# Linear attention: the block products of seven levels and the diagonal in a compact tile

### What does this kernel compute?

```python
b = jnp.cumsum(g_, axis=2)                                  # log decay, per key feature
o_inter = jnp.einsum('bhtk,bhkv->bhtv', q_ * jnp.exp(b), state)
diff = b[:, :, :, None, :] - b[:, :, None, :, :]
decay = jnp.where(causal, jnp.exp(jnp.minimum(diff, 0.0)), 0.0)
att = jnp.einsum('bhtk,bhsk,bhtsk->bhts', q_, k_, decay)    # t >= s only
o_intra = jnp.einsum('bhts,bhsv->bhtv', att, v_)
```

### Which lines change?

Level 0 multiplies 64 keys by 64 queries of each chunk and head; level 1 two blocks of 32 by 32. Levels 2 to 6 multiply each run of 32 tokens by its own odd halves only (16 columns), and the diagonal each run of 32 by itself; the four runs of a chunk go to the four partition quarters of a bank. A level's products now fill one bank (level 0: two). Levels 0 and 1 are copied straight into `g_att`; the others go by one masked copy each into a compact tile `g_ac`, which is spread into `g_att` by four copies after the diagonal. `g_ac` is cleared by a second memset. Waits are recounted.

```diff
+GB = 32
+        g_ac = at("g_ac", [P, TT, H4, GB], F32, o_A + 25088)
...
                 def level(lv):
                     pe.wait_ge(gs["Z"], lv + 1)
-                    for pair in range(2):
-                        m = 2 * lv + pair
-                        if m >= 3:
-                            pe.wait_ge(gs["ev"], 2 * m - 4)
-                        for c in (2 * pair, 2 * pair + 1):
-                            for h in range(H4):
-                                z = g_z[lv % 2][:, h, c * P:(c + 1) * P]
-                                odd = z.rearrange("p (n two e) -> p n two e", two=2, e=P >> (lv + 1))[:, :, 1, :]
-                                to = c % 2 * 2 * P + h * P // 2
-                                mm = nc.tensor.matmul(bank[5 + m % 3][:, to:to + P // 2], z, odd, start=True, stop=True)
+                    m = lv + 1 if lv else 0
+                    if m >= 3:
+                        pe.wait_ge(gs["ev"], m - 2)
+                    for c in range(TT):
+                        for h in range(H4):
+                            z, n = g_z[lv % 2][:, h, c * P:(c + 1) * P], c * H4 + h
+                            if lv == 0:
+                                to = n % 8 * 64
+                                mm = nc.tensor.matmul(bank[5 + c // 2][0:64, to:to + 64], z[:, 0:64], z[:, 64:P],
+                                                      start=True, stop=True)
+                            elif lv == 1:
+                                for b in (0, 64):
+                                    mm = nc.tensor.matmul(bank[7][b:b + GB, n * GB:(n + 1) * GB], z[:, b:b + GB],
+                                                          z[:, b + GB:b + 2 * GB], start=True, stop=True)
+                            else:
+                                for b in range(0, P, GB):
+                                    odd = z[:, b:b + GB].rearrange("p (n two e) -> p n two e", two=2, e=P >> (lv + 1))[:, :, 1, :]
+                                    mm = nc.tensor.matmul(bank[5 + m % 3][b:b + GB, n * GB // 2:(n + 1) * GB // 2],
+                                                          z[:, b:b + GB], odd, start=True, stop=True)
...
                 def diagonal():
+                    pe.wait_ge(gs["ev"], LEVELS - 1)
                     for c in range(TT):
                         for h in range(H4):
-                            mm = nc.tensor.matmul(bank[5 + m % 3][:, h * P:(h + 1) * P], g_k[:, h, cols], g_q[:, h, cols],
+                            for b in range(0, P, GB):
+                                cols = slice(c * P + b, c * P + b + GB)
+                                mm = nc.tensor.matmul(bank[7][b:b + GB, n * GB:(n + 1) * GB], g_k[:, h, cols], g_q[:, h, cols],
...
                 def place(lv):
+                    if lv == 0:
+                        for m in range(2):
+                            dve.wait_ge(gs["mm"], m + 1)
+                            V.tensor_copy(g_att[0:64, 2 * m:2 * m + 2, :, 64:P].rearrange("p c h t -> p (c h) t"),
+                                          bank[5 + m][0:64, :].rearrange("p (q t) -> p q t", t=64)).then_inc(gs["ev"], 1)
+                        return
...
+                    if lv == 1:
+                        for b in (0, 64):
+                            ins = V.tensor_copy(g_att[b:b + GB, :, :, b + GB:b + 2 * GB].rearrange("p c h t -> p (c h) t"),
+                                                products[b:b + GB, :].rearrange("p (q t) -> p q t", t=GB))
+                        ins.then_inc(gs["ev"], 1)
+                        return
...
-                        V.copy_predicated(to, mask, products).then_inc(gs["ev"], 1)
+                    V.copy_predicated(to, mask, products).then_inc(gs["ev"], 1)
+
+                def spread():
+                    dve.wait_ge(gs["ev"], LEVELS + 2)
+                    for b in range(0, P, GB):
+                        ins = V.tensor_copy(g_att[b:b + GB, :, :, b:b + GB].rearrange("p c h t -> p (c h) t"),
+                                            g_ac[b:b + GB, :, :, :].rearrange("p c h t -> p (c h) t"))
+                    ins.then_inc(gs["ev"], 1)
...
                 V.memset(g_att[:, :, :, :], 0.0)
+                V.memset(g_ac[:, :, :, :], 0.0)
...
                 V.tensor_tensor(g_z[1][:, :, :], g_z[1][:, :, :], g_k[:, :, :], ALU.mult).then_inc(gs["kd"], 1)
+                spread()
                 evac(18)
```

More of the change, by code:

```diff
@@ L117, in constants @@
     lv = np.zeros((P, 8, P))
-    for n in range(LEVELS):
+    key, token = np.arange(P)[:, None] % GB, np.arange(GB)[None, :]
+    for n in range(2, LEVELS):
         h = P >> (n + 1)
-        lv[:, n] = (a // (2 * h) == b // (2 * h)) & ((a // h) % 2 == 0) & ((b // h) % 2 == 1)
-    lv[:, 7] = a == b
+        level = (key // (2 * h) == token // (2 * h)) & ((key // h) % 2 == 0) & ((token // h) % 2 == 1)
+        lv[:, n, 0:GB // 2] = level[:, (np.arange(GB) // h) % 2 == 1]
+    lv[:, 7, 0:GB] = key == token
     masks = np.concatenate([lv, np.where(b <= a, 0.0, NEG)[:, None], np.where(a < b, 0.0, NEG)[:, None]], axis=1)
@@ new lines, in level @@
+                    if m >= 3:
[16 more added lines that the diff above has]
+                                                          z[:, b:b + GB], odd, start=True, stop=True)
+                        if lv == 0 and c % 2:
+                            mm.then_inc(gs["mm"], 1)
@@ L604, in level @@
+                    if lv:
                         mm.then_inc(gs["mm"], 1)
                 def diagonal():
+                    pe.wait_ge(gs["ev"], LEVELS - 1)
                     for c in range(TT):
-                        m = 2 * LEVELS + c
-                        pe.wait_ge(gs["ev"], 2 * m - 4 if c < 3 else 4 * LEVELS + 1)
                         for h in range(H4):
-                            cols = slice(c * P, (c + 1) * P)
-                            mm = nc.tensor.matmul(bank[5 + m % 3][:, h * P:(h + 1) * P], g_k[:, h, cols], g_q[:, h, cols],
-                                                  start=True, stop=True)
@@ L615, in diagonal @@
-                        mm.then_inc(gs["mm"], 1)
+                            n = c * H4 + h
+                            for b in range(0, P, GB):
+                                cols = slice(c * P + b, c * P + b + GB)
+                                mm = nc.tensor.matmul(bank[7][b:b + GB, n * GB:(n + 1) * GB], g_k[:, h, cols], g_q[:, h, cols],
+                                                      start=True, stop=True)
+                    mm.then_inc(gs["mm"], 1)
                 def v_turn(f):
@@ L625, in end_keys @@
                     pe.wait_ge(gs["evac"], 16)
-                    pe.wait_ge(gs["ev"], 8 * TT)
+                    pe.wait_ge(gs["ev"], LEVELS + 2)
                     for c, b in enumerate((2, 3, 6)):
@@ L638, in outputs @@
                         pe.wait_ge(gs["qd"], 1)
+                        pe.wait_ge(gs["ev"], LEVELS + 3)
                     for hp in range(2):
@@ L1257, in gla @@
                         v_copy(lv - 1)
-                act.wait_ge(gs["mm"], 2 * LEVELS)
+                act.wait_ge(gs["mm"], LEVELS + 1)
                 nc.scalar.activation(g_z[0][:, :, :], g_b[:, :, :], ACT.Exp).then_inc(gs["E"], 1)
@@ L1781, in exponents @@
                     if lv >= 2:
-                        dve.wait_ge(gs["mm"], 2 * (lv - 1))
+                        dve.wait_ge(gs["mm"], lv)
                     V.tensor_tensor(z[:, :, 1, :], b[:, :, 1, :], ref, ALU.subtract)
@@ L1792, in place @@
                 def place(lv):
-                    mask = masks_bf[:, lv:lv + 1, :].bitcast(U16).broadcast_to([P, H4, P])
-                    if lv < LEVELS:
[L1796 to L1811, removed]
-                        V.copy_predicated(to, mask, products).then_inc(gs["ev"], 1)
@@ new lines, in place @@
+                    if lv == 0:
[4 more added lines that the diff above has]
+                        return
+                    m = lv + 1
+                    dve.wait_ge(gs["mm"], m + 1)
+                    products = bank[5 + m % 3]
@@ new lines, in place @@
+                    if lv == 1:
[4 more added lines that the diff above has]
+                        return
+                    if lv > 2:
+                        dve.wait_ge(gs["ev"], lv + 1)
+                    to = g_ac[:, :, :, :].rearrange("p c h t -> p (c h) t")
@@ new lines, in place @@
+                    if lv < LEVELS:
+                        e = P >> (lv + 1)
+                        to = to.rearrange("p q (n two e) -> p q n two e", two=2, e=e)[:, :, :, 1, :]
+                        products = products[:, 0:8 * GB].rearrange("p (q n e) -> p q n e", q=16, e=e)
+                        mask = masks_bf[:, lv:lv + 1, 0:GB // 2].bitcast(U16).broadcast_to([P, 16, GB // 2])\
+                            .rearrange("p q (n e) -> p q n e", e=e)
+                    else:
+                        products = products[:, :].rearrange("p (q t) -> p q t", q=16)
```

(3 more changed lines are left out.)

### Where does the old version spend its time?

One profiled execution on the slowest core, in us unless ns is written; L12 is line 12 of the kernel. 1 busy time (PEld: TensorE's weight loads), 2 busy tenths in 40 slices (PEclk: granted clock), 3 DMA queues, 4 the chain that ended last, 5 costly groups with the idle time before them and its releaser, 6 DMA issues.

```text
span 2870.8 us, 38439 instructions
## 1 busy us (share of the span) xinstructions
PE 2826.8 (98%) x13860; PEld 2278.6 (79%) x13860; DVE 1346.0 (47%) x1980; ACT 809.7 (28%) x1477; POOL 2038.8 (71%) x2346
## 2 busy tenths in 40 slices
PE   9999999999999999999999999999999999999998
PEld 7888888878756888887777778888877777888887
DVE  3854666035576466613764453232065444623201
ACT  2242222023476222201434432110043444211101
POOL 6748989779635688877845577777786455877774
PEclk9999999999999999999999999999999999999999
DMA  4112222223200233222221222232222122222222
GB/s 156 61 49 92 99 97 95 95 91 116 81 2 2 74 97 100 96 95 95 82 67 59 67 88 96 95 99 99 95 92 78 59 67 73 90 99 97 95 95 95
DMA packets 66360, 242.54 MB, mean 84 GB/s; under 512 B 7488, under 2 KB 7616, under 8 KB 66240
## 3 DMA queue, kind: packets, MB, share of 16 engines
q1 hardware_dynamic: 66240, 240.95, 25.2%
HBM read 238.82 MB, written 2.10 MB: 84 GB/s over the span
## 4 chain that ended last, share of the span: by engine, by line
PE 90%; DVE 6%; POOL 2%; issue 1%; ACT 1%; DMA 0%; SPq 0%; DVEq 0%; ACTq 0%
PE bank L488 26%; PE bank L490 26%; PE bank L489 26%; POOL w_lo L464 1%; PE bank L912 1%; PE bank L837 1%; PE bank L1090 1%; PE bank L854 1%; DVE ss L1669 1%; PE bank L603 1%; PE bank L1005 1%; DVE XL L1657 1%; PE bank L1048 1%; PE bank L1061 1%; PE bank L986 1%
## 5 line engine op out<-in xcount | busy, mean ns | idle before, releaser
L464 POOL TENSOR_TENSOR w_lo<-w_raw,w_hi 128x256 fp32r<-128x256 f32 x1784 | 1482.5, 862 | 35.8
L461 POOL CAST w_hi<-w_raw 128x1024 fp32r<-128x1024 f32 x446 | 488.6, 1096 | 686.3 <-DMA w_raw<-weights_dram 685.6
L488 PE MATMUL bank<-XH,w_hi 128*128 128x512 f32 x2416 | 958.1, 397 | 9.0 <-DVE XL L1657 4.3
L490 PE MATMUL bank<-XH,w_lo 128*128 128x512 f32 x2416 | 942.4, 390 | 0.0
L489 PE MATMUL bank<-XL,w_hi 128*128 128x512 f32 x2416 | 941.9, 390 | 0.0
L488 PEld LDWEIGHTS bank<-XH,w_hi 128*128 128x128 f32 x2416 | 454.4, 188 | 113.6 <-issue 10.1
L490 PEld LDWEIGHTS bank<-XH,w_lo 128*128 128x128 f32 x2416 | 454.1, 188 | 96.4
L489 PEld LDWEIGHTS bank<-XL,w_hi 128*128 128x128 f32 x2416 | 454.7, 188 | 93.8 <-issue 2.6
L1680 DVE TENSOR_TENSOR X<-X,bank 128x512 f32<-128x512 f32 x64 | 43.8, 684 | 512.6 <-PE bank L490 512.3
L490 PE MATMUL bank<-hid_h,w_lo 128*128 (+1 forms) x704 | 273.9, 389 | 0.0
L488 PE MATMUL bank<-hid_h,w_hi 128*128 (+1 forms) x704 | 273.9, 389 | 0.0
(11 more groups left out here) (348 smaller groups left out, 3374.7 us busy)
## 6 DMA issues: line engine op xcount, KB each, us to landing
w_raw<-weights_dram SPq DMA_DIRECT2D x446, 512.0 KB, 3.4
x_tok<-x_dram SPq DMA_DIRECT2D x4, 512.0 KB, 5.7
out_dram<-y_tok SPq DMA_DIRECT2D x4, 512.0 KB, 4.0
const_sb<-consts_dram SPq DMA_DIRECT2D x1, 834.0 KB, 11.6
par_sb<-params_dram SPq DMA_DIRECT2D x1, 665.0 KB, 10.0
masks_in<-masks_dram SPq DMA_DIRECT2D x1, 640.0 KB, 12.6
y_gain<-gain_out_dram SPq DMA_DIRECT2D x1, 512.0 KB, 6.1
const_sb<-consts_dram SPq DMA_DIRECT2D x1, 129.0 KB, 2.1
```

Source lines behind the costliest of these rows:

```text
L461: nc.gpsimd.tensor_copy(w_hi[s][:, :, :], w_raw[s][:, :, :]).then_inc(s_hi, 1)
L464: ins = nc.gpsimd.tensor_tensor(w_lo[s][:, rows, :], w_raw[s][:, rows, :], w_hi[s][:, rows, :].bitcast(F32), ALU.subtract)
L488: nc.tensor.matmul(out_ap, w_hi[slot][:, j, :], xh, start=start, stop=False)
L490: return nc.tensor.matmul(out_ap, w_lo[slot][:, j, :], xh, start=False, stop=stop)
```

### How fast was the old version?

| | |
|---|---|
| time, median of 3 runs | 2874.49 us (2873.88 to 2876.15) |
| the profiled execution's own time | 2872.57 us |
| its span | 2870.8 us |
| TensorE multiplies busy | 2826.8 us (98%) |
| TensorE weight loads busy | 2278.6 us (79%) |
| VectorE busy | 1346.0 us (47%) |
| ScalarE busy | 809.7 us (28%) |
| GpSimd busy | 2038.8 us (71%) |
| granted TensorE clock, mean | 0.997 |
| chain that ended last | PE 90%, DVE 6%, POOL 2% |

### Faster or slower?

New time over old: 0.9961, so close to no change.

| | before | after |
|---|---|---|
| time, median of 6 runs each | 2872.86 us | 2860.66 us |
| ratio, 95% interval | | 0.9961 (0.995 to 0.9971) |
| the same, measured once more: 10 and 7 runs | 2872.14 us | 2861.84 us |
| its ratio and interval | | 0.9968 (0.9956 to 0.9979) |
| the profiled execution's own time | 2872.57 us | 2858.50 us |

The change makes the kernel faster, by 12.2 us between the first medians and by 10.3 us between the second.

The account below looks back on a forecast made before the run. TensorE, busy 98% of the span, was taken as the bound, with VectorE's loop nearly as long. The sum 4.9 plus 1.7 plus 1.7, less 0.8, gave 7.5 us: 2867.0 us, range 2862.5 to 2872.0.

Parts of the forecast that it names:

- TensorE alone would gain 13 us: Linear attention: narrow multiplies save TensorE 1.7 us in each of levels 2 to 6 and the diagonal, some 13 in all.
- The last level begins 4.9 us earlier: Level 6: VectorE's cheaper placings, less the second memset, allow a start 2.6 us earlier, plus 2.3 us of existing slack.
- The last level's multiplies and the diagonal give 1.7 us each: TensorE, level 6 and diagonal: 64 narrow multiplies take about 1.8 us where 16 wide took about 3.5.
- The spread costs 0.8 us: Four copies after the diagonal, up to 0.68 us each, end about when TensorE reaches the first outputs; 0.8 us taken off.
- The gain reaches the end: Behind the first outputs TensorE sets the pace, so the whole 7.5 us arrives at the kernel's end.
- The way to a slower kernel: Levels and diagonal: small multiplies keep a wide one's 0.22 us, time about 2940 us; chance of slower by over 0.2%: 0.08.

### Why was the prediction right in its mechanism and wrong in its sizes?

The main cause of the measured gain: the narrow multiplies, which take four quarters of the array in turn, cut a level on TensorE from 3.7 to 1.3 us, and the single masked copy cuts VectorE's placing from 1.4 to 0.4 us; the two engines' loops were equally long (9.5 us a level), so neither cut brings much without the other. From the last key tile to the first feed-forward layer the changed kernel takes 192.0 us for 201.7, 9.8 us less (8.9 in a second profile). With the masked copies made four times, and everything else as changed, that stretch took 199.4 us. With the multiplies of levels 2 to 6 ordered so that consecutive ones hit the same quarter it took 203.2 us, an estimated 200.1 without a stretch at half the granted clock. So with either half taken away, 2.3 us or less of the 9.8 were left.

What failed is the size of three terms of the predicted sum, all of them too cautious: 1.7 us gained in the last level and in the diagonal (2.2 and 2.3 measured), VectorE done 2.6 us earlier (3.3 measured), and 0.8 us lost to the spread (0.1 measured).

**TensorE alone would gain 13 us, but VectorE's loop holds it back.** Right in kind. At the prices measured (2.1 us for level 0, 1.2 for level 1, 1.3 for each other level and the diagonal) TensorE alone would have gained an estimated 18 us. In the changed kernel TensorE waits 1.2, 1.8, 1.0 and 0.5 us for VectorE's scaling ahead of levels 2 to 5, where it never waited before. With VectorE alone made lighter (the keys' scaling left out of levels 3 to 6) these waits were gone from level 4 on, and the stretch fell by 3.1 us to 188.9. That TensorE never waits in the linear attention held for the levels alone: ahead of the output product it waits 0.9 us for VectorE, in both kernels.

**The last level begins 4.9 us earlier: 2.6 by VectorE and 2.3 of slack.** Too small by 0.6. Counted from the last key tile it began at 66.2 us for 71.7, 5.5 earlier: VectorE finished its scaling 3.3 us earlier, and 2.2 us of slack were used. The placings shrank by 1.0 us each as reckoned; the rest lies in VectorE's other instructions, which vary between 1.2 and 2.1 us for the same work.

**The last level's multiplies and the diagonal give 1.7 us each.** Too small: from the start of one to the start of what follows it they gave 2.2 and 2.3. This is the mis-sized price. The prediction took 28 ns for a narrow multiply from a group of 32 with 64 columns; 64 multiplies then cost 1.8 us. With 16 or 32 columns the level and the diagonal took 1.27 and 1.30 us, 20 ns a multiply; no run shows how much of the difference the columns make. The Trainium skill, "TensorEngine Tiling (Array Packing)", under "Key Properties", says that different tiles can load weights and multiply in parallel; the trace agrees, with 1.27 us for a level that takes 3.92 us when consecutive multiplies share a quarter. The Trainium skill, on the same page under "Instruction Overhead", gives about 60 cycles for each multiply, however short. At 2.4 GHz and two records a multiply (128 a level) that would be an estimated 3.2 us a level; the run that stays on one quarter is near it (3.92 us), the rotating one is far below, so here the measurement decides.

**The spread costs 0.8 us.** It cost about 0.1. It was longer than reckoned (3.89 us for at most 2.7), but it ended at 150.62 us and the first outputs began at 150.77: almost all of it lay under TensorE's next tile.

**The gain reaches the end.** Right as far as the traces can tell: from the first outputs to the first feed-forward layer both kernels take 110.2 us, so nothing of the 9.8 us is given back there. Behind it the unchanged program varies by some us from one execution to the next, and the medians lie 12.2 and 10.3 us apart. The four terms as measured, 5.5 + 2.2 + 2.3 - 0.1, make 9.9 us for the predicted 7.5.

**The range, 2862.5 to 2872.0 us.** Its low edge was wrong by 1.8 us, and the forecast of 2867.0 by 6.3. Of these, 2.3 are the sum: 9.8 us for 7.5. Another 1.6 are the starting point: it was the median of three runs of the kernel before (2874.49 us), and six runs gave 2872.86. The remaining 2.4, the part of the 12.2 us between the medians that lies beyond the 9.8, fit chance, and no run shows a cause in the change: 2,600 us of unchanged program behind the change took 2593.7 and 2599.9 us in two profiles of the kernel before, and 2595.7 and 2599.1 in two of the changed one. In the two profiles compared first this alone made 4.2 us, 2.0 of them by a stretch at half clock near 805 us in the one profile.

**The way to a slower kernel, 0.22 us for every small multiply.** It did not come: 1.27 us for 64 is 0.02 us each. It would have come in part with the other order of the same multiplies, 0.06 us each.

The Trainium skill, "TensorEngine Tiling (Array Packing)", under "PSUM Bottleneck", warns that after a fourfold speedup on TensorE the copy out of PSUM may become the bottleneck. The trace agrees in kind: VectorE became the bottleneck, though the copy is a small part of it (0.43 us a level, beside some 6 us of exponents and scaling).

### What carries over to other kernels?

Where two engines' loops are equally long, price a change to both, and then ask which of the two ends last: here the narrow multiplies without the lighter placing brought 2.3 of the 9.8 us, and the lighter placing with five dear levels an estimated 1.6. The small multiplies paid here because consecutive ones go to different 32-column quarters (1.27 us a level for 3.92), so the innermost loop belongs to the quarters. And a range for the time has to hold the chance of the whole program, not only of the stage that changes: profile the unchanged kernel twice before a difference of a few us behind the change is explained.

### What did the runs show of the hardware that was not expected?

- The order of the same narrow multiplies is worth a factor of three: 1.27 us against 3.92 us for 128 records of 16 columns, with the granted clock at 1.00 in both.
- A long run of narrow multiplies stops for want of instructions, as it seems: issued twice, they left TensorE idle without a releaser for 11.9 us in levels 2 to 5, up to 3.7 us at a time, and each stop ended 1.2 to 1.4 us after a packet of instructions had landed. In the changed kernel itself 0.5 and 0.6 us of that show on these multiplies in its two profiles.
- The granted clock fell in some profiles where TensorE waited among narrow multiplies, and not in others; what decides it stays open. Both profiles of the kernel before have no half clock in the levels. The first profile of the changed kernel has none either, though TensorE waits 1.2 and 1.8 us ahead of levels 2 and 3; the second, with the same waits, has 3.4 us at a granted clock of 0.50 (1.2 GHz) in level 3, after TensorE had been busy for 1.64 of 3.60 us. It cost nothing that lasted: by level 5 TensorE was level with the first profile again, since VectorE set the pace. Where TensorE set the pace, with consecutive multiplies on the same quarter, 6.8 us at half clock cost an estimated 3.0 us. With the multiplies issued three times there are several such stretches, beside the stops for want of instructions, and from the last key tile to the first feed-forward layer it took 247.6 us.
